# Three more slot pairs of an input projection as Strassen products, with the slots reordered

## The edit

The linear unit's first value and gate slots become slots 0 and 1; latent queries become 2 and 3, latent keys 4, small columns 5, the linear unit's second two 6 and 7; forget gates stay 8 and 9. Slots 2, 6 and 8 begin Strassen pairs. Heads are now 0, 1 and 4, and products 0 and 1 of pair 2 run among the first heads. The store of X moves from behind the load of slot 4 to ahead of the second load of pair 2. VectorE makes the convolution's first product and taps earlier, with the new combinations among them; the tanh of the gates moves to after the combinations. The diff, cut to its core:

```diff
-MIXED = (10, 12, 14, 16, 18, 20)
+MIXED = (2, 6, 8, 10, 12, 14, 16, 18, 20)
 LATE = (22, 24, 26)
...
 PAIRS = MIXED + LATE + (NPROJ, NPROJ + 2)
 PRODUCTS = (0, 1, 2, 3, 5, 4, 6)
+USE[2] = (0, 1, 4, 2, 3, 5, 6)
...
@@ layer_loads
+    loads.remove((4, 0))
+    loads.insert(3, (4, 0))
@@ new
+def head_bank(l, j, h):
+    return (j + l + h) % 2
@@ sync engine, per layer
                     if (j, y) == (PAIRS[0], 1):
                         sp.wait_ge(SEMS["w_sums"], 16 * (NSUMS // LAYERS) * (l + 1))
-                    load(LAYER0 + NLOADS * l + k, load_source(l, j, y))
-                    if (j, y) == (4, 0):
+                    if (j, y) == (2, 1):
                         sp.wait_ge(SEMS["x1_ready"], 10)
                         sp.wait_ge(SEMS["x2"], 2 * KD * l)
                         for t in range(KD):
                             sp.dma_start(out[t], XK[:, t, :]).then_inc(SEMS["x_again"], 16)
+                    load(LAYER0 + NLOADS * l + k, load_source(l, j, y))
@@ tensor engine, first layer's start (the second's, at the end of layer 0, alike)
-                    for j in (1, 2, 3):
-                        head(l, j, 0)
-                for j in range(4):
+                    head(l, 1, 0)
+                    late(2, 0, 1)
+                    head(l, 4, 0)
+                for j in (0, 1, 4):
                     head(l, j, 1)
+                late(2, *USE[2][2:])
+                part(5)
                 d_sums()
-                part(4)
-                part(5)
+                late(6, *PRODUCTS)
...
                 d_query(1)
-                part(6)
                 d_query(2)
                 d_query(3)
-                part(7)
                 d_keys(0)
+                late(8, 0, 1, 2)
                 d_keys(1)
                 d_values()
-                part(8)
-                part(9)
+                late(8, 3, 5, 4, 6)
@@ scalar engine
+                head(l, 0, HF[1])
+                head(l, 1, HF[1])
+                step(act.drain())
+                af(PJ2[:, 7, :], PJ2[:, 7, :], ACT.Tanh, scale=0.5)
+                mark("a_act")
+                head(l, 4, HF[1])
+                log_exp()
+                late(2, *USE[2][2:])
+                act.wait_ge(SEMS["late_added"], NADDED * l + 1)
+                af(SQD[:, 0:2, :], PJ2[:, 18:20, :], ACT.Square)
+                mark("d_tok")
+                evac(5, 16)
...
+                late(6, 2, 3, 5, 4, 6)
+                for h in range(HEADS):
+                    query(h)
+                act.wait_ge(SEMS["late_added"], NADDED * l + 2)
+                af(PJ2[:, 9, :], PJ2[:, 9, :], ACT.Tanh, scale=0.5)
+                mark("a_act")
...
+                    if h == 0:
+                        act.wait_ge(SEMS["late_added"], NADDED * l + 3)
+                        af(PJ2[:, 0:2, :], PJ2[:, 0:2, :], ACT.Tanh, scale=0.5)
+                        mark("b_act")
@@ vector engine
+                join()
                 for x in range(4):
                     side_sum(x)
                 gated(0)
-                taps(0, 0, 3)
-                query_turned(0)
-                query_turned(1)
-                taps(0, 3, 12)
-                query_turned(2)
-                taps(0, 12, 14)
-                query_turned(3)
+                taps(0, 0, 12)
+                mix_added(2)
+                taps(0, 12, 20)
+                key_turns()
+                taps(0, 20, 23)
+                key_norms()
                 c_prep()
-                taps(0, 14, TAPS)
+                taps(0, 23, TAPS)
+                mix_added(6)
+                for h in range(HEADS):
+                    query_turned(h)
                 gated(1)
-                taps(1, 0, 6)
+                taps(1, 0, 14)
                 scores(0)
                 scores(1)
+                mix_added(8)
...
```

More of the change, by code:

```diff
@@ L115 @@
 PLACES = [GATES[sum(PLACES[:p]):sum(PLACES[:p + 1])] for p in range(len(PLACES))]
-MIXED = (10, 12, 14, 16, 18, 20)
+MIXED = (2, 6, 8, 10, 12, 14, 16, 18, 20)
 LATE = (22, 24, 26)
-LATE_DST = {10: 2, 12: 4, 14: 10, 16: 12, 18: 14, 20: 20, 22: 26, 24: 24, 26: 22}
+LATE_DST = {2: 18, 6: 8, 8: 0, 10: 2, 12: 4, 14: 10, 16: 12, 18: 14, 20: 20, 22: 26, 24: 24, 26: 22}
 PAIRS = MIXED + LATE + (NPROJ, NPROJ + 2)
@@ L123 @@
 USE = {j: PRODUCTS for j in PAIRS}
+USE[2] = (0, 1, 4, 2, 3, 5, 6)
 USE[NPROJ] = (0, 3, 4, 5, 2, 1, 6)
-MIXES = [(j, x) for j in MIXED for x in PRODUCTS]
+MIXES = [(j, x) for j in MIXED for x in USE[j]]
 MIX_PLACES = [2, 2, 1, 2, 2, 2, 2, 1, 2, 2, 2, 1] * 2
-MIX_PLACES = [MIXES[sum(MIX_PLACES[:p]):sum(MIX_PLACES[:p + 1])] for p in range(len(MIX_PLACES))]
+MIX_PLACES = [MIXES[21:][sum(MIX_PLACES[:p]):sum(MIX_PLACES[:p + 1])] for p in range(len(MIX_PLACES))]
 NADDED = len(MIXED) + 8
@@ L156, in in_bank @@
     return (j + l) % 2
+def head_bank(l, j, h):
+    return (j + l + h) % 2
 def late_bank(l, j, x):
     if j in MIXED:
-        return (MIXES.index((j, x)) + l) % 2
+        return (MIXES.index((j, x)) + l + (j != 2)) % 2
     return (j // 2 - LATE[0] // 2 + l + (x in (1, 3, 4))) % 2
@@ L420, in build @@
         LATE_GT = {j: GT[0 if j == 24 else 1] for j in LATE}
-        LATE_GT |= {j: PJ2[:, 22 - 2 * (y % 2):24 - 2 * (y % 2), :] for y, j in enumerate(MIXED)}
+        LATE_GT |= {j: PJ2[:, 20 + 2 * (y % 2):22 + 2 * (y % 2), :] for y, j in enumerate(MIXED)}
         LATE_GT[20] = PJ2[:, 16:20:3, :]
@@ L1035, in mix, with late @@
                         late(j, x)
-                def late(j, *products):
+                def late(j, *products, l=l):
                     right = (HN[:, 0:4, HF[0]], HN[:, 4:8, HF[0]], SIDE[:, 1], SIDE[:, 0], HN[:, 4:8, HF[1]], SIDE[:, 2], SIDE[:, 3])
@@ L1050, in late @@
                                      start=(k == 0), stop=(k == 3))
-                            if k == 0 and z == 0:
+                            if k == 0 and z == 0 and (j, y) != (2, 0):
                                 freed(ins, (ring_at(l, j, y) - 1) % WSLOTS)
@@ L1141, in b_values @@
                 def b_values():
-                    pe.wait_ge(SEMS["late_added"], NADDED * l + 2)
+                    pe.wait_ge(SEMS["late_added"], NADDED * l + MIXED.index(12) + 1)
                     for x in range(2):
@@ L1291, in head @@
                             slot(r)
-                        take(in_bank(l, j))
+                        take(head_bank(l, j, h))
                     for x in range(lo, hi):
@@ L1295, in head @@
                             pe.wait_ge(*n("hn_ready"))
-                        ins = mm(bank(in_bank(l, j))[:, 0:256], ring[:, r, x * P:x * P + P], HN[:, x, HF[h]], start=(x == 0), stop=(x == KD - 1))
-                        if x == 0 and (j == 0) == (h == 0) and not first:
+                        ins = mm(bank(head_bank(l, j, h))[:, 0:256], ring[:, r, x * P:x * P + P], HN[:, x, HF[h]],
+                                 start=(x == 0), stop=(x == KD - 1))
+                        if x == 0 and (j, h) in ((0, 0), (1, 1), (4, 0)) and not first:
                             freed(ins, (r - 1) % WSLOTS)
+                        if x == 0 and (j, h) == (4, 1):
+                            freed(ins, ring_at(l, 1))
                     if hi == KD:
-                        ins.then_inc(SEMS[f"ba{in_bank(l, j)}"], 1)
+                        ins.then_inc(SEMS[f"ba{head_bank(l, j, h)}"], 1)
                 def first_sum(h):
@@ L1505, in _ @@
                     head(l + 1, 1, 0)
-                    head(l + 1, 2, 0)
-                    head(l + 1, 3, 0, 0, 4)
+                    late(2, 0, 1, l=l + 1)
+                    head(l + 1, 4, 0, 0, 4)
                     pre_sum(1)
-                    head(l + 1, 3, 0, 4, KD)
+                    head(l + 1, 4, 0, 4, KD)
                 else:
@@ L1858, in head @@
                 def head(l, j, q, w=256):
-                    b = in_bank(l, j)
+                    b = head_bank(l, j, int(q == HF[1]))
                     full(b)
                     o = bank(b)[:, 0:w]
[L1862 to L1866, removed]
+                    if j == 4:
+                        af(SQD[:, 2, q], o, ACT.Square)
+                    released(af(PJ2[:, 17 if j == 4 else 6 + j, q], o, ACT.Copy), b)
                 def evac_gate(j, dst, x):
@@ L1885, in late @@
                         released(af(dst[x], bank(b)[:, 0:256], ACT.Copy), b)
-                        if x in (4, 6) or (j, x) == (26, 5):
+                        if x in (5 if j == 2 else 4, 6) or (j, x) == (26, 5):
                             mark("late_copied")
@@ L1969, in _ @@
                     first_root(HF[1])
[L1970 to L1975, removed]
+                    head(l, 1, HF[0])
+                    late(2, 0, 1)
+                    head(l, 4, HF[0])
+                head(l, 0, HF[1])
[10 more added lines that the diff above has]
+                evac(5, 16)
                 mark("d_misc")
@@ L1983, in _ @@
                 af(RD[:, :, :], RD[:, :, :], ACT.Exp, scale=-0.5).then_inc(SEMS["d_root"], 1)
```

(87 more changed lines are left out.)

## The program it belongs to

```python
h = rms_norm(x, pre_norm_g[l])                    # x: 512 tokens x 1024
proj = h @ w_in[l]                                # 28 slots of 128 columns
(a_val, a_glu, a_gate, b_q, b_f, b_i, b_gate,
 c_xbc, c_dt, c_z, d_cq, d_ckv, d_kr, d_gate) = jnp.split(proj, split_at, axis=-1)
y_a = conformer_conv_branch(a_val, a_glu, a_gate, ...)  # a_val*sigmoid(a_glu), 31-tap convolution
y_b = hgrn2_branch(b_q, b_f, b_i, b_gate, ...)          # b_f: forget gate
y_c = ssd_branch(c_xbc, c_dt, c_z, ...)
y_d = mla_branch(d_cq, d_ckv, d_kr, d_gate, ...)        # latent queries, latent keys, rotary keys
y = jnp.concatenate([y_a, y_b, y_c, y_d], axis=-1) @ w_out[l]
x = x + rms_norm(y, post_norm_g[l])
```

## Baseline

| what | value |
|---|---|
| median of 3 runs | 1460.87 us (1459.31 to 1461.12) |
| the profiled execution's own time | 1458.45 us |
| its span | 1456.7 us |
| TensorE (PE) busy | 1436.0 us, 99% |
| TensorE weight loads (PEld) busy | 1157.0 us, 79% |
| VectorE (DVE) busy | 968.5 us, 66% |
| ScalarE (ACT) busy | 484.3 us, 33% |
| chain that ended last | PE 90%, DVE 7%, ACT 1%, issue 1% |
| weight-sum transfers (wsum) on GpSimd's queue | 136 + 44 |

### One profiled run, no edit

How to read it: one execution, slowest core, us unless ns; L and a number is a source line. 1 busy time by engine, 2 the same in 40 slices (tenths; PEclk the granted TensorE clock), 3 DMA queues, 4 the chain that set the end, 5 groups by cost and what they waited for, 6 DMA issues and landing times.

```text
span 1456.7 us, 20061 instructions
## 1 busy us (share of the span) xinstructions
PE 1436.0 (99%) x7620; PEld 1157.0 (79%) x7620; DVE 968.5 (66%) x1743; ACT 484.3 (33%) x1034; POOL 165.8 (11%) x220
## 2 busy tenths in 40 slices
PE   9999999999999999999999999999999999999997
PEld 6886677888888888888888864887788846877885
DVE  6839476733678666677843439888773569987753
ACT  3674544440121111111100123335463343345452
POOL 0152000000001222212222122220000000000000
PEclk9999999999999999999999999999999999999999
DMA  6211111142125766666766676674343232322352
GB/s 222 87 44 58 59 58 58 59 158 79 63 83 145 188 170 176 171 177 173 188 159 178 164 219 135 174 189 127 103 160 120 98 108 66 102 90 86 102 202 72
DMA packets 64671, 184.67 MB, mean 127 GB/s; under 512 B 7584, under 2 KB 11936, under 8 KB 64064
## 3 DMA queue, kind: packets, MB, share of 16 engines
q1 hardware_dynamic: 44208, 133.96, 26.7%
q0 software_dynamic: 20368, 49.43, 16.5%
HBM read 177.07 MB, written 53.48 MB: 158 GB/s over the span
## 4 chain that ended last, share of the span: by engine, by line
PE 90%; DVE 7%; ACT 1%; issue 1%; DVEq 1%; DMA 0%; ACTq 0%; SPq 0%
PE PS L929 21%; PE PS L1049 12%; PE PS L996 9%; PE PS L1026 6%; PE PS L749 5%; PE PS L600 5%; PE PS L1296 4%; PE PS L873 4%; PE PS L1463 3%; PE PS L1442 3%; PE PS L589 2%; PE PS L705 2%; PE PS L843 1%; PE PS L1068 1%; PE PS L1105 1%
## 5 line engine op out<-in xcount | busy, mean ns | idle before, releaser
L1798 ACT ACTIVATE SC<-PS 128x257 f32<-128x257 f32 x60 | 23.1, 385 | 371.3 <-PE PS L929 292.3
L929 PE MATMUL PS<-SC 128*128 128x257 f32 x624 | 144.0, 380 | 1.7 <-DVEq L2305 1.6
L1049 PE MATMUL PS<-X,ring 128*128 128x256 f32 x576 | 134.8, 382 | 0.0
L929 PEld LDWEIGHTS PS<-SC 128*128 128x128 f32 x624 | 118.2, 190 | 19.6 <-DVEq L2305 2.5
L2260 POOL DMA_DIRECT2D wsum<-wst x136 | 87.2, 704 | 341.4 <-ACT SC L1791 136.6
L1049 PEld LDWEIGHTS PS<-X,ring 128*128 128x128 f32 x576 | 106.9, 190 | 21.9 <-issue 8.4
L1049 PE MATMUL PS<-HN,ring 128*128 128x256 f32 x432 | 100.2, 382 | 0.0
L2941 DVE SCALAR_TENSOR_TENSOR SC<-SC 128x512 f32<-128x512 f32 x120 | 90.1, 751 | 5.8 <-DVE SC L2924 1.0
L1049 PEld LDWEIGHTS PS<-HN,ring 128*128 128x128 f32 x432 | 80.7, 190 | 12.9 <-issue 1.9
L1885 ACT ACTIVATE PJ<-PS 128x256 f32<-128x256 f32 x126 | 48.3, 386 | 125.9 <-PE PS L1049 125.1
L1026 PE MATMUL PS<-HN,ring 128*128 128x512 f32 x192 | 83.9, 593 | 0.0
(11 more groups left out here) (562 smaller groups left out, 2801.8 us busy)
## 6 DMA issues: line engine op xcount, KB each, us to landing
ring<-wst SPq DMA_DIRECT2D x164, 512.0 KB, 4.0
wsum<-wst POOLq DMA_DIRECT2D x136, 256.0 KB, 4.7
ring<-wsum SPq DMA_DIRECT2D x46, 512.0 KB, 3.3
wsum<-wsum POOLq DMA_DIRECT2D x44, 256.0 KB, 4.5
ring<-wst SPq DMA_DIRECT2D x22, 256.0 KB, 2.8
outT<-X SPq DMA_DIRECT2D x18, 256.0 KB, 4.7
X<-xT SPq DMA_DIRECT2D x16, 264.0 KB, 5.9
X<-outT SPq DMA_DIRECT2D x16, 256.0 KB, 4.7
```

What stands on the lines that cost most here:

```text
L929: ins = mm(PS[at % 8 // 2][:, at % 2, 0:257], left[:, b * P:b * P + P], right[:, b, :], start=(b == 0), stop=(b == 3))
L1049: ins = mm(bank(b)[:, 0:256], pair_block(l, j, x)[:, k * P:k * P + P], right[x][:, k, :], start=(k == 0), stop=(k == 3))
```

## Timing with the edit

Run time stayed within half a per cent, up by 0.3%.

The changed kernel takes 1464.80 us (median of 20 runs, 1458.69 to 1477.72); the kernel before took 1460.47 us beside it (20 runs, 1458.65 to 1462.44). The ratio is 1.003, with an interval of 1.0019 to 1.0041: slower by 4.3 us. The spread grew from 4 us to 19 us. The profiled execution of the changed kernel took 1463.73 us, with a span of 1461.9 us.

The account below looks back on a forecast made before the run. TensorE, busy without a gap through the input projections, was taken as the bound: 1460.9 - 7.6 (matmuls removed) + 0.2 (keys' slot in halves) + 4 (stores held up by weight sums) = 1457.5 us, range 1450 to 1466.

Parts of the forecast that it names:

- The work removed: Input projections: three Strassen pairs in place of six dense slots in each of two layers remove 5 to 10 us, likeliest 7.6.
- The stores would be held up: Second layer: X's store waits for weight sums ending at 1147 to 1158 us, 0 to 11 us; 4 us charged.
- Each microsecond of matmul removed there should come off the end: Input projections: TensorE is busy without a gap, so all matmul time removed shortens the kernel, likeliest 7.6 us.
- no net loss: VectorE: three more combinations per layer, but the convolution can begin some 20 us earlier, so nothing was charged.

Follow-up runs that it names:

- run 150: Not a run label: in "transfers that run 150 us longer", run is a verb, said of the weight-sum transfers in the changed kernel.

## Review

### Why the prediction was wrong

The prediction was 1457.5 us, a gain of 3.4; measured was a loss of 4.3. Two of its steps failed: it charged the longer weight sums only for a store in the second layer and put their overlap with the first layer's output projection at nothing, and it let all the matmul time that is removed come off the end. A layer is told here in three stages: the projection (to the first attention score), the mix (from there to the first output product) and the output stage.

**The work removed: right, and a little too small.** I took 7.6 us for three Strassen pairs in place of six dense slots in each of two layers, by 0.454 us for a matmul of half width. In the traces two dense slots take 13.74 us from start to start (897.56 to 911.30 us in the kernel before) and a product 1.73 us, so a pair takes 12.1: 1.64 us a pair, 9.8 us in all.

**"The stores would be held up": this step failed; the transfers were the right suspect, and what they delay was wrong.** I saw that 48 more weight-sum transfers end at 1147 to 1158 us; the last landed at 1153.7. I then charged 4 us for the second layer's store of X waiting for them. It did not wait, since X was complete only at 1154.4 us. That wait was hidden rather than absent: by an estimate from the traces, without the 4.5 us lost in the first layer's output stage X would have been complete near 1150 us and the store would have waited nearly 4 us. What I put at nothing is that transfers that run 150 us longer share the DMA engines with everything loaded in that time. The first layer's output projection reads X back and loads weights at the same time; its next load took 9.4 us to land, where the median in the kernel before was 4.7, TensorE idled 2.6 us and then ran at half clock, and the stage grew from 24.3 to 28.7 us. **This is the main cause of the measured time.** With those transfers alone added to the kernel before, and nothing else of the change, it took 1464.37 us against 1460.33, 4.0 us of the 4.3. With the transfers only begun earlier, the changed kernel took 1456.83 us, 8.0 us less, while the same earlier start in the kernel before changed nothing (ratio 0.9996, 0.9986 to 1.0005). The 8.0 are more than the output stage: the profiled executions differ by 4.4 us there, by 4.7 in the second projection and by 1.6 in the first. In the second, a 1 MB load queued behind the sums no longer runs beside X's store: a piece of the store took 2.6 us to land instead of 5.3 (medians), the side sums no longer waited 4.4 us for it, and the clock did not fall. What each of these is worth was not tested by itself.

The Trainium skill, on the page "DMA: Bandwidth & Descriptors", section "Queues, rings and completion order", says that each DMA engine takes turns between the queues it has work for. The traces are in line with that, though no view here shows the turns: in 1080 to 1100 us of the changed kernel GpSimd's queue takes 34.1% of the engines' time and the sync queue, with the ring's loads, 64.3%, where in the kernel before the sync queue took 74.2% and GpSimd's was absent.

**"Each microsecond of matmul removed there should come off the end", with "no net loss" on VectorE: this step failed too, and is why the gain is small even without the overlap.** The convolution on VectorE does begin earlier, and the mix gets 2.0 and 1.7 us shorter. What had no term is the copying of products out of PSUM. A dense slot left one PSUM bank to be copied in 7 us, and a pair fills two banks in 3.5 us and needs the first back. ScalarE, which does these copies in the order of its program, has 5.4 us of other work ahead of them (893.15 to 898.55 us). With the sums out of the way TensorE still waited 5.9 us for PSUM banks in the projections, which were 1.1 and 1.4 us shorter instead of 4.9 each. With ScalarE's copies moved ahead of that work in the changed kernel, the projections became 3.8 and 5.0 us shorter and the mix 3.7 and 3.9 us longer (1465.69 us, no gain). In the first layer VectorE then idled 2.45 us for a tanh that this edit had put behind the copies, and TensorE waited 2.1 us for VectorE at the first score. With the sums begun earlier, the copies moved and six of VectorE's convolution taps put behind the first scores, it was 1465.23 us: the wait went on to the next attention steps. So in neither of these orders did TensorE keep what it saved there. Whether ScalarE and VectorE have no room, or only these orders were bad, stays open, since the copies were never moved without the tanh.

**What was not in the sum: the clock.** In its profiled execution the kernel before ran at the full 2.4 GHz throughout the layers. In that of the changed kernel three waits came with 3.4 or 6.8 us at 1.2 GHz, 13.7 us in all. TensorE still waited in 1.2 us of them; by the starts of the matmuls behind the waits, against the same matmuls at full speed, the half clock cost 1.6, 1.8 and 2.7 us, 6.1 in all. Other executions show the same side: the granted clock averaged over one was 0.990 to 0.996 in the 20 of the changed kernel and 0.997 to 0.999 in the 46 of the kernel before that were taken beside the experiments.

The balance of the two profiled executions: 9.8 us less work, 3.7 us less in the mix, against 13.8 us given back in the projections (4.9 expected off each, 0.6 and 3.4 measured on) and 4.5 in the output stage, with 0.4 ahead of the layers; that is 5.2 us, the difference of the spans. The cost of the clock lies inside these numbers. Of the 13.8 us, 6.4 went when the sums began earlier; of the 7.4 that stayed, 5.9 are the waits for PSUM banks.

### What to carry to other kernels

Work done by DMA in the background is not free because nothing waits for it: write down when it ends before and after, and look at which loads with little slack lie in between. When TensorE is made faster in one stage, ask next how fast the engines that empty its PSUM banks get to them in their own program order. Where TensorE did not idle before, price a new wait at more than its own length, since the clock may fall with it, as it did here at waits of 1.9 to 3.2 us.

### What the runs showed of the hardware

The half clock does not follow from the length of the wait alone. In the changed kernel a wait of 1.92 us ahead of the forget gates' third product was followed by 3.00 us for its 8 records. With the sums begun earlier the same product waited the same time and ran at full speed, by TensorE's timeline of that kernel:

```profile
892.69 3.72 PE L1057 MATMUL PS<-HN,ring 128*128 128x256 f32 x16
898.33 1.97 PE L1057 MATMUL PS<-X,ring 128*128 128x256 f32 x8 [1.92 <-ACT PJ L1894]
```

So one and the same stall costs 1.9 us in one execution and 3.6 in another, with the matmuls behind it that also ran slower.

A wait is not needed either. In the profiled execution of the kernel before with the sums begun earlier, the clock was at 1.2 GHz from 1031.6 to 1035.0 us. TensorE had run without a gap ahead of it, last eight records on two partitions, and the 16 records there took 5.41 us, against 3.72 for the same ones in the profiled execution of the kernel before:

```profile
1028.57 1.99 PE L1224 MATMUL PS<-R,consts 2*128 2x512 f32 x8
1030.49 5.41 PE L1049 MATMUL PS<-HN,ring 128*128 128x256 f32 x16
```

The clock goes with the wider spread of the changed kernel (19 us against 4). Its three fastest executions (1458.69 to 1458.93 us) had a mean granted clock of 0.995 or 0.996, the slowest (1477.72 us) one of 0.990; a difference of 0.006 of 1476 us is, as an estimate, 9 us of the 19. What lowers the clock more in one execution than in another was not tested.
